# The mLSTM branch product's tiles placed one by one between attention heads

## What was changed

The rounds are written as lists. The first four stand behind the last tile of the projections as before, with both `H` and `rep`; each later one stands behind one tile of `brm`, in the order tile, round, tile, round. `Q` stands behind the eighth tile. The operations themselves are the same.

```diff
-    for j in range(HA + 1):
-        at_ = (N_WIN - 1, 1) if j < HA + 1 else None
-        put(*at_, ("L", HEADS[j], "V"))
-        if j:
-            put(*at_, ("T", HEADS[j - 1], "A"))
-        if j >= 2:
-            put(*at_, ("O", HEADS[j - 2], "V"))
-        if j == 2:
-            put(*at_, ("H", 0, "V"))
-        if j == 3:
-            put(*at_, ("H", 1, "V"), ("rep", 0, "V"))
-        if j == 7:
-            put(*at_, ("QS", 0, "A"))
-    put(N_WIN, 0, ("T", HEADS[HA], "A"), ("O", HEADS[HA - 1], "V"))
-    put(N_WIN, 2, ("O", HEADS[HA], "V"))
-    put(N_WIN + 1, 0, ("Q", 0, "A"))
+    last, first = (N_WIN - 1, 1), N_WIN
+    heads = dict(enumerate(HEADS))
+    steps = [[(name, heads[j - back], e) for back, (name, e) in enumerate((("L", "V"), ("T", "A"), ("O", "V"))) if j - back in heads]
+             for j in range(HA + 3)]
+    put(*last, *steps[0], *steps[1], *steps[2], ("H", 0, "V"), ("H", 1, "V"), *steps[3], ("rep", 0, "V"))
+    put(first, 0, *steps[4])
+    put(first, 1, *steps[5])
+    put(first, 2, *steps[6])
+    put(first, 3, *steps[7], ("QS", 0, "A"))
+    put(first + 1, 0, *steps[8])
+    put(first + 1, 1, *steps[9])
+    put(first + 1, 2, *steps[10])
+    put(first + 1, 3, ("Q", 0, "A"))
```

## What the kernel has to compute

```python
x = half_ffn(x, ...)                              # FFN 1
h = rmsnorm(x); p = h @ w_in                      # the projections
attn = dsa_attend(...)       # top-k of the keys, softmax with ALiBi, 8 heads of 64, one shared K and V
hm = mlstm_chunk(...)        # 4 heads of 128
hm = rms_per_head(hm) * g_mnorm * sigmoid(mo)
y = sigmoid(g_a) * (attn @ w_ba) + sigmoid(g_b) * (hm @ w_bb)
x = x + y @ w_out
x = half_ffn(x, ...)                              # FFN 2, then the final norm
```

## Baseline

| | |
|---|---|
| time, three runs (us) | 1191.65, 1198.88, 1271.23; median 1198.88 |
| the profiled execution's own time | 1198.07 us |
| its span, slowest core (core 3) | 1196.3 us |
| spans of cores 0 to 7 | 1191.3, 1167.9, 1189.2, 1196.3, 1191.3, 1190.8, 1190.7, 1190.7 us |
| granted clock of cores 0 to 7 | 0.962, 0.984, 0.964, 0.961, 0.963, 0.962, 0.962, 0.962 |
| TensorE busy, core 3 | 1158.0 us (97%) |

### Its profile

How to read it: one execution, slowest core, us unless ns; L and a number is a source line. 1 busy time by engine, 2 the same in 40 slices (tenths; PEclk the granted TensorE clock), 3 DMA queues, 4 the chain that set the end, 5 groups by cost and what they waited for, 6 DMA issues and landing times. The chain is left out here.

```text
span 1196.3 us, 23364 instructions; the slowest of 8 cores (1167.9 to 1196.3 us)
## 1 busy us (share of the span) xinstructions
PE 1158.0 (97%) x8914; PEld 1116.2 (93%) x8914; DVE 780.5 (65%) x1359; ACT 470.9 (39%) x954; POOL 664.1 (56%) x507
## 2 busy tenths in 40 slices
PE   6899999999999999999999999899999999999997
PEld 5899999999999999999999998788998776999997
DVE  5967788878777967788878777647877522322211
ACT  4544454445444444454445444523234422120010
POOL 2589999998997499999998999231000000000000
PEclk9999999999999999999999999999999955999999
DMA  8233332332223122222222241212156600587750
GB/s 251 72 106 107 107 94 87 104 106 72 106 107 112 66 106 107 106 88 90 107 107 74 105 143 70 45 70 88 71 168 235 220 1 7 188 307 273 256 168 21
DMA packets 23728, 141.05 MB, mean 118 GB/s; under 512 B 3214, under 2 KB 4574, under 8 KB 8514
## 3 DMA queue, kind: packets, MB, share of 16 engines
q1 hardware_dynamic: 23618, 139.56, 34.2%
HBM read 137.68 MB, written 1.65 MB: 116 GB/s over the span
## 5 line engine op out<-in xcount | busy, mean ns | idle before, releaser
L623 POOL TENSOR_TENSOR f1w_lo<-f1raw,f1w_hi 128x512 fp32r<-128x512 f32 x224 | 327.0, 1460 | 61.5 <-ACT f1w_hi L481 45.5
L285 PE MATMUL ps<-f1xs_lo,f1w_hi 128*128 128x260 f32 x1248 | 354.2, 284 | 5.3 <-DVE f1ev L703 4.2
L287 PE MATMUL ps<-f1xs_hi,f1w_hi 128*128 128x260 f32 x1248 | 353.2, 283 | 0.0
L286 PE MATMUL ps<-f1xs_hi,f1w_lo 128*128 128x260 f32 x1248 | 352.6, 283 | 0.0
L623 POOL TENSOR_TENSOR f1w_lo<-f1ts,f1w_hi 128x512 fp32r<-128x512 f32 x160 | 229.8, 1436 | 36.5 <-ACT f1w_hi L481 25.9
L285 PEld LDWEIGHTS ps<-f1xs_lo,f1w_hi 128*128 128x128 f32 x1248 | 235.3, 189 | 6.5 <-issue 4.6
L287 PEld LDWEIGHTS ps<-f1xs_hi,f1w_hi 128*128 128x128 f32 x1248 | 235.6, 189 | 0.0
L286 PEld LDWEIGHTS ps<-f1xs_hi,f1w_lo 128*128 128x128 f32 x1248 | 235.5, 189 | 0.0
L285 PE MATMUL ps<-f1h_lo,f1w_hi 128*128 128x260 f32 x704 | 201.5, 286 | 7.6 <-DVE xT L715 7.5
L286 PE MATMUL ps<-f1h_hi,f1w_lo 128*128 128x260 f32 x704 | 200.3, 285 | 0.0
L287 PE MATMUL ps<-f1h_hi,f1w_hi 128*128 128x260 f32 x704 | 199.6, 284 | 0.0
(11 more groups left out here) (344 smaller groups left out, 1618.8 us busy)
## 6 DMA issues: line engine op xcount, KB each, us to landing
f1raw<-in_w_up SPq DMA_DIRECT2D x44, 1024.0 KB, 5.9
w<-in_w_stream SPq DMA_DIRECT2D x28, 1024.0 KB, 6.7
f1raw<-in_w_down SPq DMA_DIRECT2D x22, 1024.0 KB, 5.9
raw<-in_w_stream SPq DMA_DIRECT2D x13, 1024.0 KB, 6.9
f1n_w_next<-in_w_stream SPq DMA_DIRECT2D x7, 1024.0 KB, 6.1
w<-in_w_down SPq DMA_DIRECT2D x6, 896.0 KB, 4.6
xT<-in_x SPq DMA_DIRECT2D x16, 260.0 KB, 11.0
w<-in_w_down SPq DMA_DIRECT2D x3, 1024.0 KB, 4.9
```

Source lines behind the costliest of these rows:

```text
L285: nc.tensor.matmul(out, w_hi, x_lo, start=first, stop=False)
L286: nc.tensor.matmul(out, w_lo, x_hi, start=False, stop=False)
L287: return nc.tensor.matmul(out, w_hi, x_hi, start=False, stop=final)
L623: nc.gpsimd.tensor_tensor(slot(w_lo, j), source(j), slot(w_hi, j).bitcast(F32), ALU.subtract)\
```

## Measured

Run time stayed within half a per cent, up by 0.31%.

| | before | after |
|---|---|---|
| median of 22 runs each (us) | 1198.51 | 1202.49 |
| ratio, 95% interval | 1 | 1.0031 [1.0018, 1.0044] |
| the profiled execution's own time (us) | 1198.07 | 1199.81 |
| its span, slowest core (us) | 1196.3 | 1198.0 |
| median of its eight cores' spans (us) | 1190.8 | 1192.5 |

The change costs 0.3%, about 4 us. In some executions the cores of one die, or of both, are at a lower clock and take longer; the ratios leave them out.

A forecast was written before the change was run, and what follows sets the result against it. TensorE, slowed by its half-level clock, was taken as the bound in attention. About 19 us saved, less 1 and 1, gives 17; late rises on some cores leave about 14 net: 1182 us, range 1172 to 1193.

The forecast's parts named there:

- The 14 us: Whole kernel: net gain expected on the slowest of eight cores, from a before that varies between 1192 and 1199 us.
- The bound: Attention, where the change acts: TensorE, slowed by its clock at 1.2 GHz, 8.92 us a round on the slowest core.
- if a tile brings the clock back there as it does at the end: Attention's five later rounds: a branch tile ahead restores full clock, saving about 4.2 us each, about 19 us.
- one or two late rounds: Attention: some cores need a second or third tile; each late round gives back 4.2 us and about 1 us.
- the rounds hold the clock: Attention rounds after a lifting tile: they stay at full clock, as on core 1, whose round takes 4.7 us.
- The size of the gain, given a rise,: Attention: about 19 us saved, less 1 us before the clock rises and 1 us for the exposed copy: 17 us.
- The rival,: Tiles between logits and outputs never lift the clock: six cost 2.03 instead of 0.98 us, copy exposed; about 1206 us.
- Weight loads: TensorE in the changed kernel: they get more lead and shouldn't bind; no size given.

## Review

### Why the prediction was wrong

The prediction was 1182 us (1172 to 1193), a gain of 14 us; measured were 1202.49 us, a loss of 0.3% [0.2%, 0.4%]. The 14 us were taken off the middle of 1192 to 1199; off the median of 1198.88 they give 1185.

**The main cause.** TensorE ran attention at the half level of 1.2 GHz, without a gap, before and after. The branch tiles were to lift the clock and didn't: on seven of eight cores the first five tiles passed at half, about 2.0 us each instead of 1.0. On the slowest core six tiles did, and the clock rose only at 1027.5 us. The eight tiles cost 14.5 us there instead of 9.0, and the copy of the transposed heads stood alone for 0.8. A tile there stood alone between a head's outputs, which have 64 columns for each load of 128 x 128 weights, and the next logits, which fill 64 of the array's 128 rows. With the prompt heads' logits on all 128 rows, which changes the values multiplied as well, and the tiles left where they were, TensorE kept or soon regained the full clock and the kernel took 1171.8 us, a ratio of 0.976 to the kernel before. The place was shown to count: with the tiles moved by one job, so that each touched a head's transposes, it took 1179.6 us (tile ahead of them, 0.982) and 1180.2 us (tile behind them, 0.984), and in the traces the clock rose in the round of the first tile on all 14 cores that were at half. The outputs' part was not tried by itself. Nor is the place the whole of it: at the fifth tile, again with logits behind it and only a transpose of 0.2 us more ahead, five of the seven cores did rise, and with about 0.9 us of work added ahead of the first tile some cores ended at times (1177 to 1187 us) that the changed kernel never showed. How much the moment of a tile counts stays open.

**The bound** was forecast as TensorE, back to back and slowed by its clock, and was right. A core that happened to have the full clock through much of attention ended at 1174.2 us when the slowest one ended at 1198.0.

**The step that failed** was "if a tile brings the clock back there as it does at the end". In the kernel before, the tile that brought it back had outputs ahead and transposes behind it; in the changed one it had outputs ahead and logits behind it. The prediction named the difference, and that logits fill only 64 rows, but let it cost one or two late rounds (about 3 us of 17) rather than the whole effect: on seven cores four or five tiles passed without a rise, and on the slowest the stretch grew by 6.6 us. The trace of the kernel before held the warning: the transposes themselves fill the array and had come round after round between half-filled logits and outputs for about 67 us, with TensorE never idle and the clock never rising on seven cores. Being busy was visibly not enough, and 2 us of a tile was little more than the 1.9 us of transposes that had failed. With two tiles back to back in that place, 4 us of such work in one piece, two of the five cores that reached them at half still stayed there.

The Trainium skill, "TensorE: Matmul & The Clock Gate", Part 1, says that the default state is throttled and that activity releases the throttle, and describes the monitor as one that watches how busy the engine is. The rises beside transposes, with TensorE busy, agree; the 60 us at half with TensorE 10.00 of 10.00 us busy do not, if busy means only that instructions run. The kernel with 128-row logits, with a clock of 0.986 to 0.992 on the mean, points to the rows in use.

**That the rounds hold the clock** once they have it was right: with the tile moved ahead of the transposes it stayed at 1.00 from 980 to 1010 us, and on the one core of the changed kernel that was up by chance it stayed up through all eight tiles.

**The size of the gain, given a rise,** was right as well: 17 us were summed for a rise at the first tile. With the tiles beside the transposes the stretch from the first logits to the attention branch went from 84.5 to 85.1 us down to 66.6 to 68.6 on the cores that reached the first tile at half, and the kernel to 1179.6 and 1180.2 us, where 1182 were forecast.

**The rival,** a tile that never lifts the clock, with six tiles at double price and the copy exposed, had 1206 us and was the right one for the slowest core; it came within 3.5 us. It priced six tiles at double, of which one had been at half before as well: measured were 5.5 us more for the tiles and 0.8 for the copy. The mistake was its weight: it was given no place in the range, which ended at 1193.

**Weight loads** didn't bind, as forecast: in the changed kernel TensorE's only wait of note from the attention branch on was the 0.8 us for the copy.

### What to carry to other kernels

Where TensorE is busy throughout and yet at half clock, look at what its matmuls fill: with logits on 64 rows the clock was down for about 67 us here, and the same arrangement of tiles with them on 128 rows took 31 us less (1171.8 against 1202.5). Where full-array work is mixed in between, try it joined to other such work: the same eight tiles in the same loop gave 1.003 between outputs and logits and 0.982 to 0.984 beside the transposes. The metric is the slowest of eight cores, so an arrangement has to lift the clock on all of them: with two tiles back to back six of eight cores had the full clock in the profiled execution, and the kernel took 1.008 of the time before.

### What the runs showed of the hardware

- A fully busy TensorE stayed at 1.2 GHz for over 60 us (windows with 10.00 of 10.00 us busy at 0.50) while a third of its time (3.71 of 10.95 us a round) went to matmuls on 64 rows. The same program with these on 128 rows, and so with other values, had a mean granted clock of 0.986 to 0.992 over the whole span, against 0.959 to 0.966 on seven of the eight cores of the changed kernel.
- The first fall isn't due to the wait alone. The wait of 2.31 us ahead of the first transposes was followed by half clock, at these transposes or in the logits behind them, on all eight cores of each of six profiled kernels with 64-row logits, and by full clock on six of eight cores with 128-row logits.
- Equal programs on eight cores differ: in each of these six one to four cores of the profiled execution rose with no tile at all, in the outputs behind transposes, and ended up to 36 us before the slowest core (1165.7 against 1201.3). What decides it wasn't tried beyond one delay of 0.85 us, which didn't settle it.
- With two short waits in a row, 0.67 and 0.78 us around a product of 0.6 us, the clock fell again on five of eight cores (0.50 from 1037 to 1039 us on one of them) and held on three; the single wait of 0.78 us in the changed kernel left it at full on all eight.
